# Column sums of four modulation vectors: 32 by 32 transposes on VectorE and one matmul each, and a later clear of the accumulator

## What was changed

The sixteen one-column products of thirds 0 and 1 go, in both modulated layers. Instead VectorE transposes each half of `mod_acc` in blocks of 32 by 32 into slot buffer 11 and sums each block's 32 columns, in the two slots behind the third's last addition; this leaves 128x64 partial sums. One product with a 128x128 matrix that has a one wherever two indices are equal modulo 32 adds the four groups of partitions, two slots later, and four small VectorE operations, one for each 32 partitions, pick the columns into `mod_vec`. The matrix is made from the identity once, in the first fold. The second third's sums no longer stand at the layer boundary. GpSimd's clear of the accumulator for each third now also waits until the third piece before its first addition's slot is reached.

```diff
@@ def modulation
-    plan.at(lo - 3, "mod_start", third=j)
+    plan.at(lo - 3, "mod_start", third=j, ready=lo - 3)
...
     if third < 2:
-        if cols_at:
-            plan.at(cols_at - 1, "mod_pre", third=j, banks=(3,))
-        plan.at(max(slot + 1, cols_at), "mod_cols", third=j, layer=layer, banks=() if cols_at else (3,), part=KT // 2 if cols_at else 0)
+        for half in range(2):
+            plan.at(slot + 1 + half, "mod_fold", third=j, half=half, n=4 * layer + 2 * third + half + 1)
+        plan.at(slot + 3, "mod_cols", third=j, layer=layer, n=2 * layer + third + 1, banks=(3,))
@@ def make_plan
     modulation(plan, 0, a + 9, a + 75)
-    modulation(plan, 1, a + 82, b - 10, b)
+    modulation(plan, 1, a + 82, b - 10)
     modulation(plan, 2, b + 9, b + 90)
     modulation(plan, 3, b + 100, b + 190)
-    modulation(plan, 4, b + 200, c - 40, c)
+    modulation(plan, 4, b + 200, c - 40)
     modulation(plan, 5, c + 9, d - 42)
@@ def tensor_program
-        elif kind in ("mod_pre", "mod_cols"):
-            w.wait_ge(s.mod_done, 2 * KT * (it.third + 1))
-            for k in range(KT // 2) if kind == "mod_pre" else range(it.part, KT):
-                done = pe.matmul(m.bank(3, k, k + 1), m.mod_acc[:, k * P:(k + 1) * P], m.ones[:, 0:1],
-                                 start=True, stop=True)
-            if kind == "mod_cols":
-                done.then_inc(s.mod_mm, 1)
+        elif kind == "mod_cols":
+            w.wait_ge(s.mod_folded, 2 * it.n)
+            pe.matmul(m.bank(3, 0, D // FOLD), m.fold_ones, m.mod_fold, start=True, stop=True).then_inc(s.mod_mm, 1)
@@ def vector_program
+        elif kind == "mod_fold":
+            if it.n == 1:
+                w.wait_ge(s.const_landed, 16)
+                dve.tensor_reduce(m.mod_fold[:, 0:FOLD], m.ident.rearrange("p (q f) -> p f q", f=FOLD), AXIS_X,
+                                  ALU.add).then_inc(s.dve_step, own.one())
+                w.wait_ge(s.dve_step, own.n)
+                ones = m.mod_fold[:, 0:FOLD].unsqueeze(1).to_broadcast([P, P // FOLD, FOLD])
+                dve.tensor_copy(m.fold_ones.rearrange("p (q f) -> p q f", f=FOLD), ones).then_inc(s.dve_step, own.one())
+                w.wait_ge(s.dve_step, own.n)
+            turned = m.slots[11]
+            w.wait_ge(s.mod_done, 2 * KT * (it.third + 1))
+            w.wait_ge(s.mod_mm, MOD_MM[it.third] - 1)
+            dve.transpose(turned[:, :], m.mod_acc[:, it.half * UNIT:(it.half + 1) * UNIT]).then_inc(s.dve_step, own.one())
+            w.wait_ge(s.dve_step, own.n)
+            dve.tensor_reduce(m.mod_fold[:, it.half * UNIT // FOLD:(it.half + 1) * UNIT // FOLD],
+                              turned[:, :].rearrange("p (j f) -> p j f", f=FOLD), AXIS_X, ALU.add).then_inc(s.mod_folded, 1)
+            w.wait_ge(s.mod_folded, it.n)
         elif kind == "mod_cols":
-            sums = m.bank(3, 0, KT)
+            sums = m.bank(3, 0, D // FOLD).rearrange("p (k q) -> p k q", q=P // FOLD)
             w.wait_ge(s.mod_mm, MOD_MM[it.third])
-            if it.third % 3 == 0:
-                dve.tensor_copy(m.mod_vec[:, KT:2 * KT], sums).then_inc(s.mod_vec_ready, 1)
-            else:
-                row = V_NORM + it.layer * KT
-                dve.scalar_tensor_tensor(out=m.mod_vec[:, 0:KT], in0=sums, scalar=1.0, in1=m.vec[:, row:row + KT],
-                                         op0=ALU.add, op1=ALU.mult).then_inc(s.mod_vec_ready, 1)
+            for q in range(P // FOLD):
+                ps = slice(q * FOLD, (q + 1) * FOLD)
+                if it.third % 3 == 0:
+                    done = dve.tensor_copy(m.mod_vec[ps, KT:2 * KT], sums[ps, :, q])
+                else:
+                    row = V_NORM + it.layer * KT
+                    done = dve.scalar_tensor_tensor(out=m.mod_vec[ps, 0:KT], in0=sums[ps, :, q], scalar=1.0,
+                                                    in1=m.vec[ps, row:row + KT], op0=ALU.add, op1=ALU.mult)
+            done.then_inc(s.mod_vec_ready, 1)
@@ def gpsimd_program
         elif kind == "mod_start":
             w.wait_ge(s.pv_done, 32)
+            w.wait_ge(s.unit_done, it.ready)
```

More of the change, by code:

```diff
@@ L40 @@
 FIRST = 1024
+FOLD = 32
 AQ, AK, AV, AG = 0, 1024, 1152, 1280
@@ L205 @@
     count: int
-ORDER = ["rows", "squares", "split", "mod_start", "mod", "unit", "evac", "resid", "sum", "row", "gate", "mod_pre", "mod_cols",
+ORDER = ["rows", "squares", "split", "mod_start", "mod", "unit", "evac", "resid", "sum", "row", "gate", "mod_fold", "mod_cols",
          "xn", "hin", "pv", "av", "ho", "ho_copy", "ho_sum", "ho_norm", "ho_scale", "ex", "zp", "wm", "tr", "rc", "hout", "mod_gate", "hg_mm", "hg_cross", "keysT", "queryT", "kT_copy", "qT_copy",
@@ L368, in halves, with modulation @@
         h["last"].append(last_out[p])
-def modulation(plan, j, lo, hi, cols_at=0):
+def modulation(plan, j, lo, hi):
     layer, third = divmod(j, 3)
-    plan.at(lo - 3, "mod_start", third=j)
+    plan.at(lo - 3, "mod_start", third=j, ready=lo - 3)
     for i in range(2 * KT):
@@ L612, in number @@
             use(it, kind, it.banks, s.ho_sq, n)
-        elif kind == "mod_pre":
-            use(it, kind, it.banks, s.mod_vec_ready, count.get("mod_cols", 0) + 1)
         elif kind == "mod_cols":
@@ L665, in __init__ @@
         self.mod_vec = sb("mod_vec", [P, 2 * KT])
+        self.mod_fold = sb("mod_fold", [P, D // FOLD])[:, :]
+        self.fold_ones = sb("fold_ones", [P, P])[:, :]
         self.lb_vec = sb("lb_vec", [P, 6 * B_HEADS])
@@ L778, in __init__ @@
         self.mod_done = sem("mod_done")
+        self.mod_folded = sem("mod_folded")
         self.mod_mm = sem("mod_mm")
```

## The computation

```python
def second_block(x, c, norm_w, mod_w, mod_b, a_w_in, a_w_out, b_w_in, b_w_out, final_norm_w):
    slopes = alibi_slopes(N_HEADS)
    cond = jax.nn.silu(c)
    for i in range(DEPTH):
        mod = cond @ mod_w[i] + mod_b[i]
        shift, scale, gate = jnp.split(mod[:, None, :], 3, axis=-1)
        h = rms_norm(x, norm_w[i]) * (1.0 + scale) + shift
...
            y = dilated_mixer(h, a_w_in[j], slopes) @ a_w_out[j]
...
            y = moba_mixer(h, b_w_in[j], slopes) @ b_w_out[j]
        x = x + gate * y
    return rms_norm(x, final_norm_w)
```

## Where the time went without the edit

| | us |
|---|---|
| median of 3 runs | 2609.84 |
| lowest and highest run | 2605.26 and 2610.92 |
| the profiled execution's own time | 2602.32 |
| its span | 2600.4 |
| TensorE busy (98% of the span) | 2543.7 |
| VectorE busy (62%) | 1623.9 |
| ScalarE busy (49%) | 1280.2 |
| GpSimd busy (1%) | 22.3 |
| VectorE splits L1575, 808 of 1219 ns, most of them 128x1024 | 982.4 |
| VectorE modulation additions L1722, 192 of 1279 ns, 128x1024 | 245.6 |

### Profiler output for the unedited kernel

The page is one execution under the profiler, slowest core; times in us unless marked ns, Lnnn a source line. Parts: engine busy times, 40 slices in busy tenths (PEclk is TensorE's granted clock), DMA queues, the critical chain, the costliest instruction groups (busy, mean ns, idle before and its releaser), DMA issues.

```text
span 2600.4 us, 38383 instructions
## 1 busy us (share of the span) xinstructions
PE 2543.7 (98%) x15966; PEld 2289.7 (88%) x15966; DVE 1623.9 (62%) x2024; ACT 1280.2 (49%) x1673; POOL 22.3 (1%) x29
## 2 busy tenths in 40 slices
PE   8899999999999999999999999999999999999998
PEld 8788787899998887998999999899988879999886
DVE  5776765567757766556555654555565566666655
ACT  5756765545656545444444443444445444444543
POOL 0000000000000000000000000000000000000000
PEclk9999999999999999999999999999999999999999
DMA  6544445577767875787577676757765557666664
GB/s 214 150 132 128 146 130 170 178 254 251 241 200 238 268 258 164 254 257 251 154 239 250 201 230 198 233 179 235 241 188 178 189 161 226 222 217 222 205 190 142
DMA packets 250461, 532.02 MB, mean 205 GB/s; under 512 B 16440, under 2 KB 18816, under 8 KB 250160
## 3 DMA queue, kind: packets, MB, share of 16 engines
q1 hardware_dynamic: 249088, 526.06, 64.0%
q0 software_dynamic: 896, 2.94, 0.4%
q10 hardware_dynamic: 304, 0.57, 0.1%
HBM read 527.41 MB, written 2.10 MB: 204 GB/s over the span
## 4 chain that ended last, share of the span: by engine, by line
PE 89%; DVE 4%; ACT 4%; issue 2%; DMA 0%; DVEq 0%; SPq 0%; ACTq 0%
PE proj L892 14%; PE proj L894 14%; PE proj L893 14%; PE proj L900 13%; PE proj L901 13%; PE proj L902 13%; PE att L940 2%; PE att L923 2%; DVE w_lo L1575 2%; ACT w_hi L1186 1%; PE att L1070 1%; PE att L986 1%; DVE slot L1696 1%; PE att L1061 1%; PE att L915 1%
## 5 line engine op out<-in xcount | busy, mean ns | idle before, releaser
L1575 DVE TENSOR_TENSOR w_lo<-raw,w_hi 128x1024 fp32r<-128x1024 f32 x808 | 982.4, 1219 | 746.7 <-ACT w_hi L1186 744.6
L1186 ACT ACTIVATE w_hi<-raw 128x1024 fp32r<-128x1024 f32 x808 | 845.5, 1052 | 779.5 <-PE proj L902 422.0
L900 PE MATMUL proj<-h_hi,w_hi 128*128 128x256 f32 x2816 | 811.4, 288 | 2.4 <-DVE h_lo L1683 2.4
L902 PE MATMUL proj<-h_hi,w_lo 128*128 128x256 f32 x2816 | 798.9, 284 | 0.0
L901 PE MATMUL proj<-h_lo,w_hi 128*128 128x256 f32 x2816 | 798.6, 284 | 0.0
L892 PE MATMUL proj<-w_hi,h_hi 128*128 128x512 f32 (+1 forms) x1800 | 724.1, 402 | 9.5 <-DVE w_lo L1575 4.5
L894 PE MATMUL proj<-w_hi,h_lo 128*128 128x512 f32 (+1 forms) x1800 | 703.4, 391 | 0.0
L893 PE MATMUL proj<-w_lo,h_hi 128*128 128x512 f32 (+1 forms) x1800 | 702.2, 390 | 0.0
L900 PEld LDWEIGHTS proj<-h_hi,w_hi 128*128 128x128 f32 x2816 | 541.9, 192 | 6.4 <-DVE w_lo L1575 2.8
L901 PEld LDWEIGHTS proj<-h_lo,w_hi 128*128 128x128 f32 x2816 | 541.8, 192 | 1.3 <-issue 0.5
L902 PEld LDWEIGHTS proj<-h_hi,w_lo 128*128 128x128 f32 x2816 | 541.3, 192 | 0.0
(11 more groups left out here) (240 smaller groups left out, 1338.9 us busy)
## 6 DMA issues: line engine op xcount, KB each, us to landing
raw<-in_a_w_in SPq DMA_DIRECT2D x320, 512.0 KB, 4.5
raw<-in_mod_w SPq DMA_DIRECT2D x192, 512.0 KB, 4.2
raw<-in_w_in_odd SPq DMA_DIRECT2D x128, 512.0 KB, 4.3
raw<-in_b_w_in SPq DMA_DIRECT2D x128, 512.0 KB, 3.8
raw<-in_w_in_even SPq DMA_DIRECT2D x96, 512.0 KB, 3.7
raw<-in_w_out_even SPq DMA_DIRECT2D x32, 512.0 KB, 4.5
raw<-in_w_out_odd SPq DMA_DIRECT2D x32, 512.0 KB, 5.8
raw<-in_a_w_out SPq DMA_DIRECT2D x32, 512.0 KB, 4.6
```

Of the source, the lines that this page charges most:

```text
L900: pe.matmul(o, hi[:, kk, ws], x_hi[:, xk], start=start and b % 2 == 0, stop=False)
L902: done = pe.matmul(o, lo[:, kk, ws], x_hi[:, xk], start=False, stop=stop and b % 2 == 1)
L1186: act.activation(m.w_hi[u.n % SPLIT_N][:, 0:size], m.raw[i][:, 0:size], ACT.Copy).then_inc(s.hi_ready, 1)
L1575: dve.tensor_tensor(m.w_lo[ring][:, 0:size], m.raw[i][:, 0:size], m.w_hi[ring][:, 0:size].bitcast(F32), ALU.subtract).then_inc(s.lo_dve, 1)
```

## A guess before measuring

TensorE was taken to bound the kernel around the change, working without a gap at the column sums. 7.3 + 3.6 + 3.4 + 1.2 + 0.3 - 1.6 = 14.2 us less gave 2596 us, range 2588 to 2604.

## Measured

| | before | after |
|---|---|---|
| median us | 2609.73 (4 runs) | 2595.41 (4 runs) |
| lowest and highest | 2605.26 and 2610.92 | 2594.64 and 2595.59 |
| profiled execution, span | 2602.32, 2600.4 | 2595.59, 2593.7 |
| TensorE busy | 2543.7 | 2530.8 |
| VectorE busy | 1623.9 | 1644.4 |

The account below looks back on a forecast made before the run.

Parts of the forecast that it names:

- Sixteen products of a layer's first vector: TensorE's queue, first vector's column sums: 3.63 us for 32 records in a layer, 7.3 us less in two layers.
- Eight products ahead of the last tile: TensorE, second vector's first eight products ahead of a layer's last tile: 1.8 us each time, 3.6 us less in all.
- The low clock behind a whole set: TensorE, two to six us behind a whole set of sums: the clock dip to 0.50 goes, 3.4 us less.
- The boundary: Layer boundaries: later GpSimd clear shortens VectorE's chain, 1.2 us less; two copies of 0.17 us leave, 0.3 us less.
- The folds: VectorE, eight pairs of transpose and reduction: 2.5 us a pair, 20 us in all, eating only its lead over TensorE.
- The way to the other side: Folds ahead of splits and attention's vector work make TensorE wait all 20 us: 2616 us; slower by over 0.2% 0.04.
- The new products: TensorE, four added products of 64 columns: 0.4 us each, 1.6 us more.

## Looking back

### Why the time came out near the forecast, and which steps missed

The forecast was 2596 us, 14.2 us less than before, and 2595.41 us were measured, with a ratio of 0.9953 (0.9938 to 0.9967). The main cause was named: 48 of the 64 one-column products stood in TensorE's queue in a stretch where TensorE never waits, and the unbroken runs of sixteen brought a stretch at half clock with them, at seven of the eight places in the four traces that have such runs. With each sixteen replaced by a single product, and no work in their place, the kernel took 2590.77 us, 0.9939 of before (0.9922 to 0.9955); that is the whole gain on offer, and the change keeps most of it.

That the medians agree within 1 us is luck. Outside the first 309 us, which the change does not touch, the trace after is only 9.9 us shorter than the trace before, against 14.2 us forecast. The kernel before ran in two groups, near 2605 and near 2610 us; three of the four runs behind its median fell in the upper one, and against the fourth, at 2605.26 us, the change also gains 9.9 us.

Step by step:

- **Sixteen products of a layer's first vector, forecast 7.3 us in two layers: held.** The 32 records took 3.63 us in each layer. With the sums reduced to one product the two places were 4.98 and 4.95 us shorter; splitting the sixteen in two runs, which keeps all products, gave 1.59 and 1.51 us by clock alone. The difference, 3.4 us at each, is the products' own time.
- **Eight products ahead of the last tile, forecast 3.6 us in two layers: held.** The two places became 1.96 and 1.85 us shorter.
- **The low clock behind a whole set, forecast 3.4 us: right in kind, not a fixed size.** The granted clock fell to 0.50, the 1.2 GHz level, while projections ran, 5.0 and 4.4 us after the first thin product, and it did not fall there in the changed kernel. The trace read for the forecast lost 1.7 us at each place. Another execution of the same kernel lost 3.4 us at each, with the fall 2.6 and 3.0 us after the first thin product, and took 2608.6 us in place of 2602.3; the kernel with the same sums and only GpSimd's clear held back lost nothing at one and 3.4 us at the other. With the sums only split in two runs two slots apart the kernel took 0.9979 of before (0.9970 to 0.9988), 5.5 us less. The page "TensorE: Matmul & The Clock Gate" of the Trainium skill (Part 1: The HAM clock gate) says that the clock has two levels, and that one kernel ran a different number of matmuls cold at its start from one run to another. The windows here agree, and show the same in the middle of a kernel, with 1.7 or 3.4 us lost for the same products.
- **The boundary, forecast 1.2 us by the later clear and 0.3 us by two moved copies: missed.** The cause of the slow operations was read rightly: with GpSimd's clear held back and nothing else changed, the first row_rstd operation (128x2 values, VectorE) took 0.17 us in place of 1.28 us at the second boundary and the three operations that normalise took 0.88 in place of 1.50 us at the first, and TensorE's first products behind the norm started 0.43 and 0.57 us earlier. In the changed kernel, which also moves the copies away, it was 0.44 and 0.58 us, so the copies gave nothing. What failed is that the forecast counted the shorter chain in full and put the clock at nothing. TensorE is idle at a boundary, the granted clock falls to 0.50, and the first projections of the next layer run at that level. In the changed kernel they started earlier, but ran 4.4 and 3.8 us at half clock in place of 3.0 and 3.2 us, and the two boundaries were only 0.6 us shorter. With the clear alone held back they were 0.1 us shorter and the kernel took 0.9997 of before (0.9987 to 1.0006). These are readings of single traces: an execution of the kernel before, unchanged, ran 6.2 us of its first boundary's projections at half clock, and that boundary was 0.9 us longer.
- **Why the clear made them slow.** The page "SBUF — State Buffer" of the Trainium skill (SBUF: two separate sides) says that a VectorE operation in a mode that uses both ports, and GpSimd, take a shared port pair as an exclusive lock, and that the other fully blocks. The durations agree: a VectorE operation of 128x2 values with one tensor input, started while the 1.80 us clear ran, took 1.28 us in place of 0.17 us and ended with the clear, while at the other boundary three operations of the same size, each with two tensor inputs, took 0.16 us each while it ran. The trace does not show the mode itself.
- **The folds (a transpose and a reduction on VectorE for each half) "should eat lead only": missed.** A transpose and a reduction took 1.24 and 1.22 us, near the 2.5 us a pair of the estimate. Splits are made three pieces ahead, but the product needs the second fold of its own time: it stood one slot behind it, and VectorE also had a weight split of 1.22 us between the two folds. TensorE waited 1.59, 0.98 and 0.48 us at three of four places, 3.1 us. With the product two slots later at those three the kernel took 2591.87 us against 2595.41 us, and TensorE waited for no fold at all. The way to the other side, all 20 us of folds on TensorE, did not come near.
- **The new products, forecast at a cost of 1.6 us: too much.** Where TensorE did not wait the place cost 0.25 us, 1.0 us for four.

So the mechanism was right and its total was not. The waits of 3.1 us and the 0.9 us of boundary that did not come took off more than the 0.6 us of cheaper products gave back, and the measured medians met the sum because the timed runs before were mostly longer than the execution that the forecast was read from. One slow execution shows 3.1 us of that in low stretches behind the sums, 2.3 us at the start of the kernel and 0.9 us at a boundary; how much each makes of the median difference is open. Over eight traces the start, ahead of any change, varied by up to 4.9 us.

### What to carry to other kernels

Thin products in the queue of a busy TensorE can cost more than their own time: here sixteen of 3.4 us lost another 1.7 or 3.4 us to the clock, once nothing, and cutting the run in two took that away with every product still there. When work moves to an engine with slack, ask how many slots lie between its last operation and the one that uses its result; two more slots here were worth 3.5 us. A gain of half a microsecond inside an idle stretch should not be counted in full if the clock falls in that stretch. And where the same program runs in two groups 5 us apart, read a difference of 10 us place by place in two traces before trusting the medians.

### What was not expected of the hardware

The same instructions of the same kernel lost 1.7 us or 3.4 us to the clock at the sums in different executions, and with the clear held back, 0 and 3.4 us in one. At each layer boundary, by contrast, all eight traces lost 3.4 us, and what varied was how much of it fell on projections. The kernel before ranged from 2602.07 to 2610.94 us in 19 runs; with the sums cut in two runs it ranged from 2599.82 to 2604.80 us in 10, and with one product in place of each set from 2589.74 to 2592.42 us in 4. A clear of 128x2048 on GpSimd (1.80 us) made a VectorE operation of two columns last 1.28 us in place of 0.17 us. A transpose of 128x1024 values in 32 by 32 blocks took 1.24 us, no more than a subtraction of that size.
